# Head 1's retrieval in six parts between the first dot products, with the row-number step at slot 7

## The chip, the core and the metric

The kernel runs on one core of one Trainium2 chip. The metric is device time in microseconds (us) of one execution, as the median of several. A core has five engines, each with its own instruction stream: PE (matmuls), DVE (vector work), ACT (activations and copies), POOL (here: gathers by index, issued as DMAs) and SP (plain DMAs). They meet through semaphores only. All DMAs of the core share 16 DMA engines.

## What is computed

One layer over 1,024 tokens of width 1,024, all in float32. The front (projection, sliding-window attention, a state-space scan, chunked attention, output projection) gives the residual `h`. Behind it comes a retrieval of single-neuron experts, and a gated embedding at the end:

```
h = h + concatenate([y_a, y_b, y_c]) @ w_out
h = h + peer_ffn(rmsnorm(h, ffn_norm), w_query, sub_keys, peer_u, peer_v)
h = h + sigmoid(rmsnorm(h, ple_norm) @ w_gate) * (p @ w_proj)

peer_ffn(u):                       # 8 heads, 16 experts of 16,384 for each
  q  = (u @ w_query) split by head into two halves
  sc = q @ sub_keys                # 2 x 128 scores a head
  top_s, top_i = top_k(sc, 16)     # of each half
  best_s, pos  = top_k(all 256 sums of the two sides, 16)
  idx   = the expert's row number; gates = softmax(best_s)
  act   = gelu(u . peer_u[idx]) * gates
  out   = sum over the 128 chosen rows of act * peer_v[idx]
```

## The kernel before

The tokens are eight tiles of 128. For each tile 128 rows of `peer_u` and 128 of `peer_v` are gathered for every token: one gather brings one row of 4 KB to each of 128 partitions. The program counts them in **slots**: slot n stands for gather n of `peer_u` and its dot product, n // 128 is the tile, n // 16 the head within all tiles (written k or kk). So slots 0 to 15 need head 0 of tile 0, slots 16 to 31 head 1.

`whole_program` (line 403) writes one list of steps, and every engine walks through it and does its own part of each step. First comes `before_slots`: the front of tiles 0 and 1 and `first_tile` (line 272). Then, for each slot, `slot_steps(n)` (line 308), and behind it the steps that `beside_slots` (line 368) puts at that slot: the second tile's queries (`second_tile`, line 283, at the slots of `SECOND_AT` = 0, 3, 4, 6, 7, 8, 9) and the fronts of the later groups of two tiles, spread by a table of costs (`PACE`). An engine never takes a step before the one ahead of it in its own list, so a wait holds up all that is behind it.

The steps of this case:

- `("top", k, i)`, i from 0 to 5, on DVE: the retrieval of head k in six parts (function `top`): best sixteen of either side (0, 1), the 256 sums (2), their best sixteen (3), the positions taken apart (4), the row numbers (5). Part 5 counts up `idx_full`, for which POOL waits, and `best_full`.
- `("g_exp", k)` on ACT, the exponential of the sixteen best sums; `("g_norm", k)` on DVE, reciprocal and product, which give the gates. They are needed when 32 slots are weighed (`weigh`, slot 35 for the first).
- `("slot", n)`: on DVE the dot product of gather n (`dot`, line 1894); on POOL `gather_u(n)` and, from slot 8 (`FIRST_V`) to 16, one `gather_v` a slot; the next one goes out at slot 53. The `peer_u` ring has seven places, so `gather_u(n)` waits for dot n - 7. The `peer_v` ring has nine.
- `("rows", m)`: PE turns the row numbers of two heads into the order in which values are summed (`rows_of_values`, by the helper at line 2369), ACT copies them as integers into `idx_v` (line 1399). The first `gather_v` of each 32 waits for this copy. `rows` 0 stands at slot 1.
- `("n2", t, n)`: norm of tile t ahead of its queries. ACT squares, sums and takes the root (lines 1360, 1109), DVE the reciprocal (`inverse`, line 1605), in one step. ACT's scaled copy of a query (`scaled_query`, line 1168) waits for it.
- `("o_add", t, c)` on DVE (line 1805) adds half c of the output projection to `h`; PE's `("n2_t", t, c)` (line 2344) turns that half afterwards. `("p1", t, u, half)` on PE is half of query unit u of tile t (line 2105), `q_t` and `q_s` turn it and multiply it by the keys (lines 2351, 2359).

A `peer_u` row and a `peer_v` row pass through the same DMA engines as the weights of the fronts: SP loads a weight block of 1 MB as soon as PE is through with the block that is three before it.

Of the kernel before, what the change touches and what calls it, by code (L numbers as in the profile page):

```python
# [101 lines left out]
def tiles_of(g):  # L102
    return range(g * GT, g * GT + GT)
# [104 lines left out]
def own_o(t, *parts):  # L208

    steps = [("o1", t, c, part) for c, part in parts or o_order(t // GT)[6 if t >= GT else 2:]]  # L210
    if t >= GT:
        return steps
    return [st for step in steps for st in [step] + [("o_add", *step[1:3])] * (step[3] == 3)]


def query_steps(g, units):
    out = []
    for u in units:
        if g and u == 0:
            first, second = ([("p1", t, u, half) for half in range(2)] for t in tiles_of(g))  # L220
            even, odd = tiles_of(g)
            out += first[:1] + [("n2_t", even, 1), ("n2", even, 1), ("o_add", odd, 1)] + second[:1] + [("n2_t", odd, 1), ("hold", even), ("n2", odd, 1)] + first[1:] + second[1:]
        else:
            out += project(g, f"q{u}")
        if u == QUERY_UNITS - 2 and g + 1 < GROUPS:
            out = out[:-2] + [("n1", g + 1)] + out[-2:]
        if u == QUERY_UNITS - 1 and g + 1 < GROUPS:
            out = out[:-2] + [("n1_r", g + 1)] + out[-2:]
        out += [(st, t, u) for st in ("q_t", "q_s") for t in tiles_of(g)]
    return out  # L230
# [37 lines left out]
def turned_norm(t):  # L268
    return [("n2_t", t, half) for half in range(2)]


def first_tile():

    first, first_keys = query_of(0, 0)
    second, second_keys = query_of(0, 1)
    tops = [[("top", k, i) for i in range(6)] for k in range(2)]
    out = first[:1] + turned_norm(0)[1:] + [("n2", 0, 1)] + [("y_t", "b", 1, half) for half in range(2)]
    out += first[1:] + [("un", 0)] + first_keys + own_o(1, (1, 0)) + tops[0] + [("g_exp", 0)] + tops[1] + [("g_norm", 0)]
    out += own_o(1, (1, 1), (0, 2)) + second[:1] + own_o(1, (0, 3)) + second[1:]
    return out + second_keys[:1] + own_o(1, (1, 2)) + second_keys[1:] + [("g_exp", 1)]  # L280


def second_tile():

    first, first_keys = query_of(1, 0)
    second, second_keys = query_of(1, 1)
    last = own_o(1, (1, 3))
    return [last[:1], last[1:], turned_norm(1) + [("n2", 1, 1)] + first, first_keys[:1] + second[:1], first_keys[1:],
            second[1:], second_keys]


# [5 lines left out]
def norm_no(t):  # L297
# [7 lines left out]
            n2_t=1.2, q_t=1.2, q_s=1.2)  # L305


def slot_steps(n):

    t, h, s = n // KK, n // TOPK % PH, n % TOPK  # L310
    out = [("slot", n)]
    k, at = divmod(n - TOP_AT, TOPK)
    k += 2
    if 2 <= k < TILES * PH and 0 <= at <= 10 and at % 2 == 0:
        out.append(("top", k, at // 2))
    if 2 <= k < TILES * PH and at == 15:
        out.append(("g_exp", k))
    if 2 <= k - 1 < TILES * PH and at == 4:
        out.append(("g_norm", k - 1))
    if n == 1:  # L320
        out.append(("g_norm", 1))
    if t < LAST and h == 6 and s == 8 and through_hbm(t + 1):
        out.append(("un_in", t + 1))
    if n < SEQ and n % PART == PART - 1:
        out.append(("gelu", n // PART))
    if t < LAST and h == PH - 1 and s == TOPK - 1:
        out.append(("un", t + 1))
    if PART < n <= SEQ + 3 and n % PART == 3:
        out.append(("weigh", n // PART - 1))
    done = n - P - BEHIND  # L330
    if done % P == 0 and done >= 0:
        out.append(("add", done // P))
    row = n + 3 - BEHIND
    if 0 <= row < SEQ and row % (EDGE * Q) == 0:
        out.append(("spread", row // (EDGE * Q)))
    return out
# [31 lines left out]
def beside_slots():  # L368

    todo = {}  # L370

    def put(n, step):
        todo.setdefault(n, []).append(step)

    late = query_steps(0, [2, 3])
    for n, steps in zip(SECOND_AT, second_tile()):
        for step in steps:
            put(n, step)
    for i, step in enumerate(late):
        put(18 + 8 * i // len(late), step)  # L380
    for g, (begin, end) in zip(range(1, GROUPS), FRONT_SPANS):
        steps = front_steps(g) + query_steps(g, range(QUERY_UNITS))
        cost = np.cumsum([PACE.get(st[0], 0.2) for st in steps])
        n, first, last = begin, slot_time(begin), slot_time(end)
        for step, c in zip(steps, cost):
            while n < end - 1 and slot_time(n + 1) < first + (last - first) * c / cost[-1]:
                n += 1
            put(n, step)
    put(FRONT_SPANS[-1][1], ("g_load",))
    put(1, ("rows", 0))  # L390
    for m in range(1, TILES * PARTS):
        put(m * PART + 25, ("rows", m))
    for m in range(TILES * PARTS):
        put(m * PART + PART + 6, ("w_turn", m))
    for t, n in enumerate(GATE_AT):
        for i, step in enumerate(gate_steps(t)):
            put(n + (4 if n < SEQ else 6) * i, step)
    for i, step in enumerate(step for step in gate_steps(LAST) if not needs_sum(step)):
        put(SLOTS - 24 + 4 * i, step)
    return todo  # L400
# [1160 lines left out]
def vector_program(nc, dve, k):  # L1561
# [242 lines left out]
        h = k.h_of(g * GT + lt)[:, c * UNIT:(c + 1) * UNIT]  # L1804
        tt(h, ps, h, ALU.add).then_inc(copied_, 1)

    def n2(t, n):
        inverse(k.n2_root, t + 1, k.rs[:, t:t + n], k.n2_rs)

    def n2_t(t, half):  # L1810
# [133 lines left out]
    for step in whole_program(LATER["DVE"]):  # L1944
        kind, *at = step
        if kind == "n1_r":
            for lt, t in enumerate(tiles_of(at[0])):
                inverse(k.n1_root, t + 1, k.ms[:, lt:lt + 1], k.n1_rs)
            if at[0] == 0:
                make_a_bias()  # L1950
        elif kind == "n1_t" and not by_scalar("n1_t", at[0]):
            n1_t(*at)
        elif kind == "p_sum":
            square_sums(*at)
            if step == ("p_sum", 0, "akv"):
                make_c_bias()
            elif step == ("p_sum", 0, "aq"):
                scale_gains()
        elif kind == "hnorm":
            head_roots(*at)  # L1960
        elif kind == "a_s":
            a_s(*at)
        elif kind == "a_e":
            a_sinks(*at)
        elif kind == "a_o":
            a_o(*at)
        elif kind == "c_bias":
            far_bias(*at)
        elif kind == "c_s":
            c_s(*at)  # L1970
        elif kind == "c_o":
            c_o(*at)
        elif kind == "x_conv":
            x_conv(*at)
        elif kind == "dt_soft":
            dt(*at)
            dt_soft(*at)
        elif kind == "dt_end":
            dt_end(*at)
        elif kind == "cs":  # L1980
            cs(*at)
        elif kind == "y_n":
            inverse(k.yn_root, at[0] + 1, k.ms[:, 2:6], k.yn_rs)
        elif kind == "b_turn":
            b_turn(*at)
        elif kind == "b_cb":
            b_cb(*at)
        elif kind == "b_off":
            b_off(*at)
        elif kind == "b_diag":  # L1990
            b_diag(*at)
        elif kind == "b_state":
            b_state(*at)
        elif kind == "z_gate":
            z_gate(*at)
        elif kind == "b_n":
            t, n = at
            inverse(k.bn_root, norm_no(t) + 1, k.ms[:, 6 + t % GT:6 + t % GT + n], k.bn_rs)
        elif kind == "y_t" and not by_scalar("y_t", at[1]):
            y_t(*at)  # L2000
        elif kind == "o_add":
            t, c = at
            o_half(t // GT, c, t % GT)
        elif kind == "n2":
            n2(*at)
        elif kind == "n2_t" and not by_scalar("n2_t", at[0]):
            n2_t(*at)
        elif kind == "top":
            top(*at)
        elif kind == "g_norm":  # L2010
            g_norm(*at)
        elif kind == "un":
            keep_un(*at)
        elif kind == "slot" and at[0] < SEQ:
            dot(*at)
        elif kind == "weigh":
            weigh(*at)
        elif kind == "add":
            add_values(*at)
        elif kind == "g_root":  # L2020
            inverse(k.g_root, at[0] + 1, k.g_ms[:, 0:1], k.g_rs)
        elif kind == "g_t" and not by_scalar("g_t", at[0]):
            g_t(*at)
        elif kind == "g_out":
            g_out(*at)
# [578 lines left out]
```

## Time and profile before

| | us |
|---|---|
| median of 3 runs | 3267.0 (3263.21 to 3267.14) |
| the profiled execution | 3262.15 |
| its span, first to last instruction | 3260.4 |
| PE busy | 2376.6 (73%) |
| DVE busy | 2170.8 (67%) |
| POOL busy | 1964.9 (60%) |
| ACT busy | 874.7 (27%) |
| DMA | 1,267 MB, mean 389 GB/s |

The page counts an engine as busy while it executes; waiting on a semaphore is idle time. A row of the timeline says when an instruction started, how long it took, and in brackets how long its engine had been idle before it and what ended that. The DMA rows say how many bytes moved in a stretch. One slice of the page is 81.5 us, so what happens in the first 300 us of the program is better read from stretches that are cut to it.

### The profile page before, as it was taken

The numbers are of one execution on the slowest core, as the hardware profiler recorded it, in microseconds if no ns is written. First come the engines' busy times: TensorE is split into PE (matmuls) and PEld (weight loads), VectorE is DVE, ScalarE is ACT, GpSimd is POOL, SyncE is SP. The second block draws the span as 40 slices with busy tenths as digits, with TensorE's granted clock in tenths as the row PEclk, the third lists the DMA queues.
The fourth block names the chain that finished last, engine by engine and source line by source line (L and its number), as shares of the span: only waits on it lengthen the run. The fifth ranks groups of instructions, "written<-read, shape, count | busy, mean of one in ns | idle before, by whom it ended". The sixth has DMA issues, their size and how long they took to land.

```text
span 3260.4 us, 34198 instructions
## 1 busy us (share of the span) xinstructions
PE 2376.6 (73%) x11010; PEld 1157.4 (35%) x11010; DVE 2170.8 (67%) x5268; ACT 874.7 (27%) x2248; POOL 1964.9 (60%) x2064
## 2 busy tenths in 40 slices
PE   8999897878888778778778777768765545555446
PEld 4754455433343445333333545233321111111111
DVE  1345878876565887695566778695657776777750
ACT  3452333342222233331222333331211111111100
POOL 0003466766556667676656657676657777777764
PEclk9999998898998877869889888868887767777768
DMA  5346999999999999999999999999999999999995
GB/s 197 134 182 234 397 420 419 417 418 398 421 420 421 420 419 410 420 403 421 420 420 421 418 393 417 420 400 421 421 419 419 419 419 419 419 419 419 420 412 236
DMA packets 332297, 1267.11 MB, mean 389 GB/s; under 512 B 37289, under 2 KB 43601, under 8 KB 313433
## 3 DMA queue, kind: packets, MB, share of 16 engines
q0 software_dynamic: 294912, 1073.87, 81.1%
q1 hardware_dynamic: 37208, 191.05, 14.6%
q8 instruction: 91, 1.49, 0.2%
q14 instruction: 86, 0.70, 0.1%
HBM read 1256.22 MB, written 12.09 MB: 389 GB/s over the span
## 4 chain that ended last, share of the span: by engine, by line
DMA 29%; POOL 14%; PE 12%; DVE 6%; issue 6%; ACT 0%; POOLq 0%; SPq 0%; DVEq 0%; ACTq 0%
DMA v_ring<-peer_v,idx_v 17%; DMA u_ring<-peer_u,idx_u 9%; POOL v_ring L1081 6%; POOL u_ring L1064 6%; PE ps L2400 5%; DVE u_ring L1894 3%; DMA front<-peer_u,idx_u 3%; PE ps L2091 2%; POOL front L1081 2%; POOL front L1064 1%; PE ps L2224 1%; PE ps L2306 1%; PE ps L2320 1%; DMA front<-c_bias_all 1%; PE ps L2192 1%
## 5 line engine op out<-in xcount | busy, mean ns | idle before, releaser
L1894 DVE CUSTOM_DVE_ANT_0 u_ring<-u_ring,ps 128x1024 f32<-128x1024 f32 x920 | 1108.6, 1218 | 531.0 <-DMA u_ring<-peer_u,idx_u 524.7
L1064 POOL DMA_INDIRECT u_ring<-peer_u,idx_u x920 | 881.6, 958 | 650.5 <-DVE idx_u L1864 270.4
L1081 POOL DMA_INDIRECT v_ring<-peer_v,idx_v x924 | 884.1, 957 | 535.3 <-PE ps L2400 283.2
L2400 PE MATMUL ps<-v_ring,spread 128*32 128x512 f32 x3696 | 708.6, 840 | 653.4 <-DMA v_ring<-peer_v,idx_v 578.3
L2400 PEld LDWEIGHTS ps<-v_ring,spread 128*32 128x32 f32 x3696 | 140.9, 134 | 970.0 <-issue 968.4
L2091 PE MATMUL ps<-front 128*128 128x512 f32 x864 | 383.3, 599 | 0.0
L2091 PEld LDWEIGHTS ps<-front 128*128 128x128 f32 x864 | 162.1, 191 | 219.5 <-issue 219.1
L2400 PE MATMUL ps<-front,spread 128*32 128x512 f32 x400 | 131.5, 877 | 110.1 <-DMA v_ring<-peer_v,idx_v 87.2
L2224 PE MATMUL ps<-front 128*128 128x256 f32 x768 | 184.9, 395 | 2.1 <-DVE soft L1716 2.1
L1894 DVE CUSTOM_DVE_ANT_0 front<-front,ps 128x1024 f32<-128x1024 f32 x104 | 126.4, 1219 | 72.4 <-DMA front<-peer_u,idx_u 70.8
L2224 PEld LDWEIGHTS ps<-front 128*128 128x128 f32 x768 | 147.5, 198 | 56.7 <-issue 36.7
L1405 ACT ACTIVATE front<-ps,consts 128x128 f32<-128x128 f32 x256 | 70.4, 387 | 340.0 <-PE ps L2344 152.6
L2320 PE MATMUL ps<-front 128*128 128x512 f32 x320 | 144.0, 606 | 0.0
L1081 POOL DMA_INDIRECT front<-peer_v,idx_v x100 | 96.5, 965 | 39.7 <-issue 28.4
L2433 PE MATMUL ps<-front 128*128 128x512 f32 x256 | 116.8, 610 | 3.7 <-DVE front L1925 3.7
L1064 POOL DMA_INDIRECT front<-peer_u,idx_u x104 | 98.4, 946 | 31.7 <-issue 24.7
L2192 PE MATMUL ps<-front 64*128 64x128 f32 x480 | 81.1, 328 | 26.5 <-DVE c_neg L1687 13.2
L2320 PEld LDWEIGHTS ps<-front 128*128 128x128 f32 x320 | 61.2, 195 | 87.8 <-issue 87.7
L2306 PE MATMUL ps<-front 128*128 128x512 f32 x192 | 86.6, 607 | 0.0
L2192 PEld LDWEIGHTS ps<-front 64*128 64x128 f32 x480 | 69.7, 227 | 45.3 <-issue 40.6
L1894 DVE DVE_READ_ACCUMULATOR2_ANT dots<- 128x1 f32 x1024 | 84.6, 83 | 0.0
L1687 DVE CUSTOM_DVE_ANT_0 front<-ps,front 128x640 f32<-128x640 f32 (+2 forms) x64 | 41.4, 655 | 61.9 <-PE ps L2192 47.5
(278 smaller groups left out, 3209.2 us busy)
## 6 DMA issues: line engine op xcount, KB each, us to landing
front<-weight_blocks SPq DMA_DIRECT2D x135, 1024.0 KB, 7.7
v_ring<-peer_v,idx_v POOLq DMA_INDIRECT x924, 14.4
u_ring<-peer_u,idx_u POOLq DMA_INDIRECT x920, 14.2
front<-x SPq DMA_DIRECT2D x14, 512.0 KB, 7.5
front<-c_bias_all SPq DMA_DIRECT2D x32, 192.0 KB, 5.7
front<-keys_turned SPq DMA_DIRECT2D x4, 1024.0 KB, 11.8
v_ring<-weight_blocks SPq DMA_DIRECT2D x4, 1024.0 KB, 5.5
front<-ple_w_gate SPq DMA_DIRECT2D x1, 4096.0 KB
```

Of the source, the lines that this page charges most:

```text
L1064: nc.gpsimd.indirect_dma_start(row, None, io["peer_u"][0], bass.IndirectOffsetOnAxis(ap=k.idx_u[:, t % 2, j:j + 1], axis=0)).then_inc(here ...
L1081: nc.gpsimd.indirect_dma_start(row, None, io["peer_v"][0], bass.IndirectOffsetOnAxis(ap=k.idx_v[:, m % 2, column:column + 1], axis=0)).the ...
L1405: act_fn(dst[:, c, :], ps[:, c * P:(c + 1) * P], ACT.Copy, scale=gains[:, c:c + 1]).then_inc(copied_, 1)
L1687: nc.vector.tensor_tensor_reduce(out=k.c_logits_of(o)[:, 0:n], in0=ps[:, 0:n], in1=k.c_bias[:, i % 2, C_KEYS - n:], scale=1.0, scalar=-NEG ...
L1894: nc.vector.tensor_tensor_reduce(out=row, in0=row, in1=k.un_ps, scale=1.0, scalar=0.0, op0=ALU.mult, op1=ALU.add, accum_out=k.dots[:, t % ...
L2091: last = mm(ps, k.uT[:, half * WCH + c, cols(t)], w[:, c, :], start=(half == 0 and c == 0), stop=(half == 1 and c == WCH - 1))
L2192: last = mm(ps[:, n * P:(n + 1) * P], k.qT_c[side, i // 2, cols(t)], k.kT_c[side, i // 2, kt % 6, :], start=True, stop=True)
L2224: last = mm(ps[:, 0:NG], w[:, j, c % 2 * P:(c % 2 + 1) * P], k.uT[:, j, :], start=(j == 0), stop=(j == DCH - 1))
L2306: last = mm(ps, k.uT[:, half * WCH + c, cols(t)], w[:, c, :], start=(half == 0 and c == 0), stop=(half == 1 and c == WCH - 1))
L2320: last = mm(ps, k.yT[:, k.o_chunks[part] + j, cols(t)], w[:, j, :], start=(part == 0 and j == 0), stop=(part == 3 and j == WCH - 1))
L2400: last = mm(k.acc_ps[32 * j:32 * j + 32, half * 512:(half + 1) * 512], centres[:, at:at + 32], row[:, half * 512:(half + 1) * 512], start= ...
L2433: last = mm(ps[:, half * 512:(half + 1) * 512], k.fT[:, c, :], k.wg[:, c, half * 512:(half + 1) * 512], start=(c == 0), stop=(c == DCH - 1))
```

## The change

Head 1's retrieval is taken out of `first_tile` and its six parts are put behind the dots of slots 0 to 5. With it move: `g_exp` of head 1 from the end of `first_tile` to slot 6; `g_norm` of head 0 from `first_tile` to slot 2, of head 1 from slot 1 to slot 9; `rows` 0 from slot 1 to slot 7. The step `n2` is split: ACT keeps it, DVE's reciprocal gets a step of its own (`n2_i`), which in tile 1 stands at slot 6 where `n2` stands at slot 4, and in later groups a few steps behind `n2`. The new steps count in the planner's costs, so that steps of later groups slide by up to about a slot.

```diff
@@ query_steps
-            out += first[:1] + [("n2_t", even, 1), ("n2", even, 1), ("o_add", odd, 1)] + second[:1] + [("n2_t", odd, 1), ("hold", even), ("n2", odd, 1)] + first[1:] + second[1:]
+            out += first[:1] + [("n2_t", even, 1), ("n2", even, 1), ("o_add", odd, 1)] + second[:1] + [("n2_t", odd, 1), ("n2_i", even, 1), ("hold", even), ("n2", odd, 1)] + first[1:] + [("n2_i", odd, 1)] + second[1:]
@@ first_tile
-    tops = [[("top", k, i) for i in range(6)] for k in range(2)]
-    out = first[:1] + turned_norm(0)[1:] + [("n2", 0, 1)] + [("y_t", "b", 1, half) for half in range(2)]
-    out += first[1:] + [("un", 0)] + first_keys + own_o(1, (1, 0)) + tops[0] + [("g_exp", 0)] + tops[1] + [("g_norm", 0)]
+    tops = [("top", 0, i) for i in range(6)]
+    out = first[:1] + turned_norm(0)[1:] + [("n2", 0, 1), ("n2_i", 0, 1)] + [("y_t", "b", 1, half) for half in range(2)]
+    out += first[1:] + [("un", 0)] + first_keys + own_o(1, (1, 0)) + tops + [("g_exp", 0)]
     out += own_o(1, (1, 1), (0, 2)) + second[:1] + own_o(1, (0, 3)) + second[1:]
-    return out + second_keys[:1] + own_o(1, (1, 2)) + second_keys[1:] + [("g_exp", 1)]
+    return out + second_keys[:1] + own_o(1, (1, 2)) + second_keys[1:]
@@ second_tile
-    return [last[:1], last[1:], turned_norm(1) + [("n2", 1, 1)] + first, first_keys[:1] + second[:1], first_keys[1:],
+    return [last[:1], last[1:], turned_norm(1) + [("n2", 1, 1)] + first, [("n2_i", 1, 1)] + first_keys[:1] + second[:1], first_keys[1:],
@@ slot_steps
-    if n == 1:
-        out.append(("g_norm", 1))
+    if n < 6:
+        out.append(("top", 1, n))
+    if n in (2, 9):
+        out.append(("g_norm", n // 9))
+    if n == 6:
+        out.append(("g_exp", 1))
@@ beside_slots
-    put(1, ("rows", 0))
+    put(7, ("rows", 0))
```

DVE, from the last part of head 0's retrieval on; `row_f`, `idx_u` and `negbest` are that part, `ISA u_ring,dots` with the row behind it is one dot product. Line numbers behind line 320 are four higher in the changed kernel. Before, head 1's retrieval follows (its first rows are shown):

```order
L1863 SCALAR_TENSOR_TENSOR row_f<-halves 128x16
L1864 CAST idx_u<-row_f 128x16
L1865 TENSOR_SCALAR negbest<-best 128x1
L1818 MAX top<-scores 128x8
L1819 MAX_INDEX top_i<-top,scores 128x8
L1820 MATCH_REPLACE scores<-top,scores 128x128
L1821 MAX top<-scores 128x8
L1822 MAX_INDEX top_i<-top,scores 128x8
```

and now an addition (`tile_io<-ps,tile_io`) and dot 0 stand there, and one part of the retrieval between two dots:

```order
L1867 SCALAR_TENSOR_TENSOR row_f<-halves 128x16
L1868 CAST idx_u<-row_f 128x16
L1869 TENSOR_SCALAR negbest<-best 128x1
L1809 TENSOR_TENSOR tile_io<-ps,tile_io 128x512
L1898 ISA u_ring,dots<-u_ring,ps 128x1024
L1898 ISA dots 128x1
L1822 MAX top<-scores 128x8
L1823 MAX_INDEX top_i<-top,scores 128x8
L1824 MATCH_REPLACE scores<-top,scores 128x128
L1825 MAX top<-scores 128x8
L1826 MAX_INDEX top_i<-top,scores 128x8
L1898 ISA u_ring,dots<-u_ring,ps 128x1024
```

The addition and the dots have moved ahead of head 1's retrieval, and `idx_u` of head 1 stands six dots further on.

PE, where tile 1's last output matmuls and its queries stand; `row_f` is the row-number step, the transposes of `tile_io` belong to tile 1's norm. Before:

```order
L2333 MATMUL ps<-v_ring,front 128x512 x4
L2369 MATMUL ps<-ident,row_f 32x32 x4
L2344 MATMUL ps<-ident,tile_io 128x128 x8
L2105 MATMUL ps<-front 128x512 x4
L2105 MATMUL ps<-v_ring,front 128x512 x4
L2351 MATMUL ps<-ident,front 128x128 x4
L2105 MATMUL ps<-front 128x512 x4
L2359 MATMUL ps<-front 128x128 x4
L2105 MATMUL ps<-front 128x512 x4
```

and in the changed kernel:

```order
L2337 MATMUL ps<-v_ring,front 128x512 x4
L2348 MATMUL ps<-ident,tile_io 128x128 x8
L2109 MATMUL ps<-front 128x512 x4
L2109 MATMUL ps<-v_ring,front 128x512 x4
L2355 MATMUL ps<-ident,front 128x128 x4
L2109 MATMUL ps<-front 128x512 x4
L2363 MATMUL ps<-front 128x128 x4
L2373 MATMUL ps<-ident,row_f 32x32 x4
L2109 MATMUL ps<-front 128x512 x4
```

The row-number step has moved behind `q_s` of tile 1, unit 0 (`MATMUL ps<-front 128x128`), past three halves of query projections. Nothing else changes places there.

ACT, the same place; `idx_v` is the copy of the row numbers, `gexp` the exponential, `scores` the copy behind `q_s`. Before:

```order
L1377 ACTIVATE scores<-ps 128x512
L1383 ACTIVATE gexp,gsum<-best,negbest 128x16
L1399 ACTIVATE idx_v<-ps 128x32
L1405 ACTIVATE front<-ps,consts 128x128 x8
L1360 ACTIVATE front,rs<-tile_io 128x1024
L1109 ACT_TABLE_LOAD
L1109 ACTIVATE rs<-rs,eps 128x1
L1168 ACTIVATE front<-ps,rs 128x512
L1371 ACTIVATE front<-ps 128x512
L1377 ACTIVATE scores<-ps 128x512
```

and in the changed kernel:

```order
L1381 ACTIVATE scores<-ps 128x512
L1409 ACTIVATE front<-ps,consts 128x128 x8
L1364 ACTIVATE front,rs<-tile_io 128x1024
L1113 ACT_TABLE_LOAD
L1113 ACTIVATE rs<-rs,eps 128x1
L1172 ACTIVATE front<-ps,rs 128x512
L1387 ACT_TABLE_LOAD
L1387 ACTIVATE gexp,gsum<-best,negbest 128x16
L1375 ACTIVATE front<-ps 128x512
L1381 ACTIVATE scores<-ps 128x512
L1403 ACTIVATE idx_v<-ps 128x32
```

The exponential and the copy of the row numbers have moved behind tile 1's norm, and the exponential has a table load ahead of it.

## Rows read from the trace of the kernel before

**Rows 1.** The page: busy shares of the engines, and GB/s in 40 slices of 81.5 us.

```profile
PE 2376.6 (73%) x11010; PEld 1157.4 (35%) x11010; DVE 2170.8 (67%) x5268; ACT 874.7 (27%) x2248; POOL 1964.9 (60%) x2064
...
GB/s 197 134 182 234 397 420 419 417 418 398 421 420 421 420 419 410 420 403 421 420 420 421 418 393 417 420 400 421 421 419 419 419 419 419 419 419 419 420 412 236
```

**Rows 2.** The page: DMA queue 0 over the span: packets, MB, share of 16 engines.

```profile
q0 software_dynamic: 294912, 1073.87, 81.1%
```

**Rows 3.** POOL in order of time: start us, us, what, [idle before <- what ended it].

```profile
275.87 1.09 POOL L1064 DMA_INDIRECT u_ring<-peer_u,idx_u  x1 [270.43 <-DVE idx_u L1864]
...
283.51 1.23 POOL L1064 DMA_INDIRECT u_ring<-peer_u,idx_u  x1 [0.30 <-issue]
288.19 0.94 POOL L1064 DMA_INDIRECT u_ring<-peer_u,idx_u  x1 [3.45 <-DVE dots L1894]
289.44 0.94 POOL L1064 DMA_INDIRECT u_ring<-peer_u,idx_u  x1 [0.30 <-DVE dots L1894]
295.43 0.94 POOL L1081 DMA_INDIRECT v_ring<-peer_v,idx_v  x1 [5.05 <-ACT idx_v L1399]
296.67 0.94 POOL L1064 DMA_INDIRECT u_ring<-peer_u,idx_u  x1 [0.30 <-DVE dots L1894]
```

**Rows 4.** DVE in order of time, from head 1's retrieval to tile 1's norm.

```profile
275.56 0.28 DVE L1818 MAX8 top<-scores 128x8 f32<-128x128 f32 x1
...
285.77 0.15 DVE L1869 RECIPROCAL gsum<-gsum 128x1 f32<-128x1 f32 x1
...
286.71 1.21 DVE L1894 CUSTOM_DVE_ANT_0 u_ring<-u_ring,ps 128x1024 f32<-128x1024 f32 x1
...
300.37 0.16 DVE L1605 RECIPROCAL rs<-rs 128x1 f32<-128x1 f32 x1 [3.75 <-ACT rs L1109]
```

**Rows 5.** PE in order of time, 278 to 309 us.

```profile
278.43 3.60 PE L2333 MATMUL ps<-v_ring,front 128*128 128x512 f32 x8
...
294.59 0.31 PE L2369 MATMUL ps<-ident,row_f 128*32 128x32 f32 x8
...
308.57 1.05 PE L2359 MATMUL ps<-front 128*128 128x128 f32 x8
```

**Rows 6.** ACT in order of time, 294 to 310 us.

```profile
294.96 0.20 ACT L1399 ACTIVATE idx_v<-ps 128x32 uint32<-128x32 f32 x1 [2.82 <-PE ps L2369]
...
298.75 1.28 ACT L1109 ACT_TABLE_LOAD   x1
...
303.90 0.69 ACT L1168 ACTIVATE front<-ps,rs 128x512 f32<-128x512 f32 x1 [3.56 <-PE ps L2105]
...
309.67 0.60 ACT L1377 ACTIVATE scores<-ps 128x512 f32<-128x512 f32 x1 [3.73 <-PE ps L2359]
```

**Rows 7.** Stretches: from:to us, length, busy us (x) by engine, PEclk, DMA share, GB/s.

```profile
286.00:295.40 9.40, 9.16 (x40) 4.82 (x40) 6.26 (x14) 1.86 (x6) 1.87 (x2) 1.00 0.65 230
...
298.00:313.00 15.00, 14.22 (x42) 6.52 (x40) 9.81 (x23) 4.19 (x7) 11.34 (x13) 1.00 1.02 413
...
276.00:313.00 37.00, 34.82 (x111) 16.29 (x109) 26.46 (x72) 9.11 (x22) 22.09 (x24) 1.00 0.85 312
```

**Rows 8.** SP's DMA issues in order of time, 294 to 309 us.

```profile
294.74 0.80 SPq L867 DMA_DIRECT2D front<-x  x2
...
300.46 0.33 SPq L861 DMA_DIRECT2D front<-weight_blocks  x1
...
308.77 0.33 SPq L861 DMA_DIRECT2D front<-weight_blocks  x1
```

**Rows 9.** Stretches in which DVE is full and DMA is not.

```profile
360.00:380.00 20.00, 17.01 (x59) 10.94 (x60) 19.55 (x45) 5.11 (x16) 10.34 (x12) 0.92 0.89 325
...
730.00:760.00 30.00, 17.69 (x73) 6.44 (x74) 29.40 (x67) 11.84 (x18) 22.57 (x22) 0.72 0.97 354
...
2150.00:2205.00 55.00, 28.56 (x149) 12.08 (x146) 52.70 (x116) 23.45 (x61) 42.27 (x42) 0.70 1.00 391
```

**Rows 10.** DVE in order of time, the norm of tile 2.

```profile
841.84 0.16 DVE L1605 RECIPROCAL rs<-rs 128x1 f32<-128x1 f32 x1 [4.11 <-ACT rs L1109]
```

More of the change, by code:

```diff
@@ L1805, in o_half, with n2_inverse @@
         tt(h, ps, h, ALU.add).then_inc(copied_, 1)
-    def n2(t, n):
+    def n2_inverse(t, n):
         inverse(k.n2_root, t + 1, k.rs[:, t:t + n], k.n2_rs)
@@ L2003, in vector_program @@
             o_half(t // GT, c, t % GT)
-        elif kind == "n2":
-            n2(*at)
+        elif kind == "n2_i":
+            n2_inverse(*at)
         elif kind == "n2_t" and not by_scalar("n2_t", at[0]):
```

## The prediction, made before the change was run

> **What bounds the kernel now.** I read the page's busy shares first, then its slices, then the DMA rate over time. No engine is full: PE 73%, DVE 67%, POOL 60% [rows 1]. The row of GB/s is the one that says something: 134 to 234 in the first four slices, then 393 to 421 from the fifth to the one before last, mostly 420 [rows 1]. 1073.87 MB of the traffic is the gathers on the software queue [rows 2], 1,024 slots times two tables, so 2,048 gathers of 0.524 MB. From about 298 us to about 3,230 us the kernel is as long as its bytes divided by 420 GB/s. Such a stream cannot catch up: whatever the DMA engines did not carry while dry is added at the end. So I price the change in bytes not moved while the stream starts, not in engine time.
>
> The start, in order. DVE finishes head 0's row numbers at 275.6 and POOL issues its first gather at 275.87 [rows 3, 4]; call these gathers u0, u1 and so on, one per slot. The ring of seven is full when u6 has been issued (283.51 + 1.23 = 284.7). DVE spends 275.56 to 285.77 on head 1's retrieval, so the first dot product, which frees the first place, begins only at 286.71, and u7 goes out at 288.19, u8 after it at 289.44 [rows 3, 4]. The next item in POOL's program is v0, the first value row. It waits for the row numbers in value order, which PE turns at 294.59 and ACT copies at 294.96; v0 starts at 295.43 after 5.05 us of waiting [rows 3, 5, 6]. DMA carried 230 GB/s from 286 to 295.4, and 413 from 298 on [rows 7].
>
> **Part 1, the retrieval of head 1 between dots.** DVE loses the block of 285.77 - 275.56 = 10.2 us ahead of the dots and gets the same instructions behind dots 0 to 5. Nothing is added or removed. The first thing after head 0 is now the addition of an output half whose matmuls start at 278.43 and take 3.6 us [rows 5], so DVE waits until 282.0, adds (0.7) and begins dot 0 at 282.7, which ends at 283.9. Its data is there: u0 has then been on its way for 7 us, and the seven gathers need 1.25 us each at 420 GB/s. u7 is no longer held by the dot but by POOL itself, 284.7 + 0.3 = 285.0, 3.2 us earlier than 288.19. u8 waits for dot 1 (283.9, then the first of the six parts, 10.2 / 6 = 1.7 as an estimate, then 1.2: 286.8) and goes out at 287.1, 2.3 us earlier. That is the gain of the change.
>
> DVE's further course: 282.0 + two additions 1.4 + six dots 7.3 + retrieval 10.2 + gates 0.4 = 301.3 for the second set of row numbers, instead of 285.7. PE's matmuls for the second addition end at 294.6, when DVE gets to it, so they add nothing.
>
> **Part 2, the row-number step at slot 7.** The step needs both heads' row numbers. On PE it now stands behind the scores of tile 1, unit 0, not ahead of tile 1's transposes. PE is busy nearly without a break here, so its place alone sets its time: the scores begin at 308.57 and take 0.9 us, so the turn is at 309.5 instead of 294.59 [rows 5]. The row numbers of 301.3 are no limit; even with head 1 finished at 285.7 the turn would stand there. ACT first copies those scores (309.67, 0.60 long) and then the row numbers, at about 310.2 [rows 6]. POOL follows 0.47 us after the start of that copy, as before (295.43 - 294.96), so v0 goes out at 310.7, **15.3 us later**.
>
> Who is queued behind it: everything on POOL. u9 stands behind v0 in program order (296.67 in the trace, [rows 3]), so between 288.2 and 310.7 POOL issues nothing, though dots 2 to 8 free places for u9 to u15. DVE does dots 6 to 8 and then stands from about 305 until u9, issued at 311.9, has landed.
>
> **What that costs in bytes.** From 276 to 313 us the kernel moved 312 GB/s x 37 us = 11.5 MB [rows 7]. In the new order that stretch holds nine gathers, 4.72 MB; the two x tiles that SP issues at 294.74, 1.05 MB; and the two weight blocks of 300.46 and 308.77, 2.10 MB [rows 8]. I take these SP loads as unmoved, since PE frees their places and PE's times don't change. Sum 7.87 MB, and the stream is full again from about 313 (it took 295.4 to 298 before). Missing: 11.54 - 7.87 = 3.67 MB, at 420 GB/s **8.7 us**. The 3.2 and 2.3 us of part 1 are in this number: both gathers have landed by 313 either way.
>
> Bounds: at most the whole 15.3 us, if what flows in the gap bought nothing. At least 8.7 - 4.5 = 4.2 us, if the stretch from 360 to 380 us, where DMA runs at only 325 GB/s [rows 9] and leaves 95 x 20 = 1.9 MB or 4.5 us unused, takes a part over. I take 8.7: in that stretch DVE is busy 19.55 of 20 us with dots and retrieval, and it meets the same work with the same ring however late it comes.
>
> **Part 3, exponential and reciprocals.** The exponential of head 1 moves behind the square root of tile 1's norm, so ACT loads a table ahead of it and another ahead of the next square root: two more loads of 1.28 us [rows 6]. The first falls after the scaled copy of 303.90, ends near 305.9 and delays the next copy to 306.4; PE asks for it only at 308.57. Zero, while 2 us of cover hold. The gates of head 1 wait for slot 9 and are first needed at slot 35. Zero. The reciprocal of tile 1's norm now follows dot 6, at 302.6; ACT wants it at 303.90 [rows 6]. Zero, with 1.3 us of cover. Its wait of 3.75 us at 300.37 [rows 4] goes, but what is late next is u9, 10 us later. In the three later groups the same split removes one wait of 4.11 us, at 841.84 [rows 10], and a shorter one. The slice there, the eleventh, shows 421 GB/s [rows 1]: zero.
>
> The planner's costs gain a few entries, so front steps of later groups slide by at most about a slot against the dots. Zero in the mean, 3 us either way: the crowded stretches of groups 1 and 3, at 354 and 391 GB/s [rows 9], cost (66 x 30 + 29 x 55) / 420 = 8.5 us together, and a third of it is what I let them change.
>
> **A rule beside the rows.** Of the first seven gathers, issued under head 1's retrieval, the last took 1.23 us and the first 1.09, where 0.94 is usual [rows 3]. The Trainium skill (SBUF — State Buffer, SBUF: two separate sides) says that a VectorE operation in a two-port mode locks GpSimd out, so that descriptors of a POOL-issued DMA are written only when it ends. By that rule interleaving takes casts and scalar operations from under these issues and gives back some 0.4 us, a sum of 8.3; by the rows of the other issues at 0.94 it gives nothing.
>
> **Rivals.** (a) *The gap is partly taken over* by the stretch of 360 to 380 us, as bounded above: +4.2, 3271. For it: DMA has room there. Against it: DVE has none. (b) *The restart is worse.* PE does not wait for slots before tile 2, so during the delay it frees about one more 1.05 MB block, whose load is then mixed into the full stream, and DMA is idle later when it would have been useful: 2.5 us more, 11.2, 3278. For it: SP's loads follow PE [rows 8]. Against it: it is one block at most, since PE itself then waits for work of slot 26. The Trainium skill (DMA: Bandwidth & Descriptors, Queues, rings and completion order) says that each DMA engine takes turns between the queues that have work. By that a block does not wait behind the backlog of gathers, which speaks for this case; no row here shows the turns. (c) *Not slower*: the shifted plan thins the crowded stretches of groups 1 and 3, where DVE is busy 29.4 of 30 and 52.7 of 55 us and DMA starves [rows 9]. It pays 8.5 us when all of it goes, and decides from 8.7: 3267; with (a) as well, 3263. The slices below 420 lose some 28 us in all [rows 1], so a plan that is luckier throughout would pass -6.5. For it: both stretches hold additions and norms that the edit touches. Against it: it removes no DVE work, and the waits that it removes lie elsewhere. (d) *The change doesn't do what it says*: the order shows it done, so no chance.
>
> **How the numbers follow.** The profiled execution took 3262.15 us, 4.9 under the median of 3267.0. The sum against it is 3270.9; carried to the median, 3275.7, or 0.27%. About 0.2% (6.5 us) is what a measurement of this kernel can tell from no change. Chances: forecast (6.5 to 11 us) 0.52, (b) 0.18, (a) 0.20, (c) 0.10, half of it for the luckier plan. So slower 0.52 + 0.18 = 0.70, same 0.20 + 0.05 = 0.25, faster 0.05. The range leaves out (c) and the far end of (b): 3267 to 3284.
>
> **What would show it.** Dot 0 at about 282.7, u7 at 285.0, u8 at 287.1; the turn of row numbers on PE at 309.5 and v0 at 310.7, with POOL idle some 22 us before it; 213 GB/s from 276 to 313; a slot late in the program later by 8 to 9 us; DMA at 420 GB/s otherwise. I am wrong if v0 goes out before 305, if SP's loads fill the gap, or if the difference at slot 30 is gone by slot 60. If the gap is there and the end is not later, (a) or (c) holds, and the rates of 360 to 380 and of the crowded stretches tell which.

## The result, and the profile of the changed kernel

| | kernel before | changed kernel |
|---|---|---|
| median of 9 runs each, us | 3267.14 (3263.21 to 3271.23) | **3278.14** (3272.11 to 3279.76) |
| the profiled execution | 3262.15 | 3272.11 |
| its span | 3260.4 | 3270.4 |

The ratio of the changed kernel to the one before is 1.0026, with an interval of 1.0018 to 1.0035. That is 8.5 us slower (5.9 to 11.4). The medians differ by 11.0 us and the two profiled executions by 10.0.

The page's busy shares and its GB/s in slices, of the changed kernel, answer [rows 1]:

```profile
PE 2370.2 (72%) x11010; PEld 1157.3 (35%) x11010; DVE 2169.6 (66%) x5268; ACT 877.9 (27%) x2250; POOL 1960.3 (60%) x2064
...
GB/s 197 133 181 190 387 415 420 418 417 410 421 421 421 420 419 403 420 394 421 421 420 421 420 419 412 420 396 417 420 420 419 420 419 419 419 419 419 420 414 236
```

Every engine does the same work. ACT has two more instructions, the two table loads. The fourth and fifth slices have lost, 190 and 387 for 234 and 397. Of the later ones some have lost 4 to 9 GB/s and the tenth and twenty-fourth have won, 410 for 398 and 419 for 393.

POOL in order of time:

```profile
284.81 0.94 POOL L1068 DMA_INDIRECT u_ring<-peer_u,idx_u  x1 [0.30 <-issue]
287.24 0.94 POOL L1068 DMA_INDIRECT u_ring<-peer_u,idx_u  x1 [1.49 <-DVE dots L1898]
310.32 0.93 POOL L1085 DMA_INDIRECT v_ring<-peer_v,idx_v  x1 [22.15 <-ACT idx_v L1403]
311.56 0.94 POOL L1068 DMA_INDIRECT u_ring<-peer_u,idx_u  x1 [0.30 <-issue]
```

These are u7, u8, v0 and u9, and answer [rows 3]: u7 and u8 are earlier (288.19 and 289.44 before), v0 is 14.9 us later, and POOL has issued nothing for 22 us. PE's turn of the row numbers and ACT's copy of them, ahead of it:

```profile
308.28 1.05 PE L2363 MATMUL ps<-front 128*128 128x128 f32 x8
309.26 0.30 PE L2373 MATMUL ps<-ident,row_f 128*32 128x32 f32 x8
...
309.86 0.19 ACT L1403 ACTIVATE idx_v<-ps 128x32 uint32<-128x32 f32 x1
```

DVE, which has nothing to do with the delay of v0:

```profile
282.76 1.21 DVE L1898 CUSTOM_DVE_ANT_0 u_ring<-u_ring,ps 128x1024 f32<-128x1024 f32 x1
...
300.74 0.17 DVE L1868 CAST idx_u<-row_f 128x16 uint32<-128x16 f32 x1
...
319.70 1.22 DVE L1898 CUSTOM_DVE_ANT_0 u_ring<-u_ring,ps 128x1024 f32<-128x1024 f32 x1 [15.25 <-DMA u_ring<-peer_u,idx_u]
```

Dot 0 begins at 282.76, head 1's row numbers (the cast) are ready at 300.9, 8.4 us before PE turns them. After dot 8 DVE waits 15.25 us for u9 to land.

The stretches of [rows 7] and the one behind them, with the columns explained there; the last number is GB/s:

```profile
286.00:295.40 9.40, 8.86 (x32) 4.74 (x32) 8.53 (x27) 1.65 (x4) 0.94 (x1) 1.00 0.60 237
298.00:313.00 15.00, 14.22 (x49) 6.58 (x48) 6.34 (x14) 5.58 (x11) 2.07 (x3) 1.00 0.52 180
276.00:313.00 37.00, 34.82 (x111) 16.53 (x109) 21.01 (x58) 10.41 (x24) 10.62 (x12) 1.00 0.63 217
313.00:333.00 20.00, 18.19 (x66) 9.75 (x66) 9.11 (x27) 8.62 (x15) 15.12 (x17) 1.00 1.00 396
```

The front of the program was the same in both and the delay begins behind it: 217 GB/s for 312 over the 37 us, of which the stretch from 298 to 313 fell from 413 to 180.

**A common clock for all kernels.** The execution of each kernel starts its first gather somewhere between 275.9 and 281.1 us. What stands ahead of it is the same but for the reciprocal that is a step of its own in some, and executions of both kinds lie early and late, so this is a difference between executions. Below, times of the start are therefore counted from the first gather (275.87 before, 275.97 in the changed kernel), and the length of a kernel is its span less the first gather: 2984.5 before, 2994.4 changed. The last gather of the program, a value row, shows the same shift of 10.7:

```profile
3222.27 0.94 POOL L1081 DMA_INDIRECT v_ring<-peer_v,idx_v  x1 [0.30 <-issue]
```

in the kernel before, and in the changed kernel

```profile
3233.06 0.94 POOL L1085 DMA_INDIRECT v_ring<-peer_v,idx_v  x1 [0.31 <-issue]
```

### The profile page after: what moved, and what is told of

It is laid out like the page before. It is cut to its first block, busy times and chain, and to the rows that moved or that the text cites. A ratio compares the mean times of both kernels' runs of the same rounds, so it can differ in the third digit from the quotient of the medians.

```text
span 3270.4 us, 34202 instructions
## 1 busy us (share of the span) xinstructions
PE 2370.2 (72%) x11010; PEld 1157.3 (35%) x11010; DVE 2169.6 (66%) x5268; ACT 877.9 (27%) x2250; POOL 1960.3 (60%) x2064
## 4 chain that ended last, share of the span: by engine, by line
DMA 40%; PE 28%; POOL 14%; DVE 9%; issue 7%; ACT 1%; POOLq 0%; DVEq 0%; SPq 0%; ACTq 0%
DMA v_ring<-peer_v,idx_v 26%; DMA u_ring<-peer_u,idx_u 12%; PE ps L2404 8%; POOL v_ring L1085 6%; POOL u_ring L1068 6%; PE ps L2095 6%; DVE u_ring L1898 5%; PE ps L2228 2%; PE ps L2337 2%; PE ps L2324 1%; PE ps L2310 1%; DMA front<-peer_u,idx_u 1%; PE ps L2085 1%; PE ps L2302 1%; PE ps L2109 1%
```

## The experiments

Each kernel was timed in five rounds against the kernel before, on one chip with it. Theory G says that the loss is made of the gathers that queue behind v0, so that the place of the row-number step and of the first `gather_v` in the programs decides. Theory R says that it comes from the rest of the change: head 1's retrieval between the dots, the norm in two steps, the shifted plan.

**The row-number step alone.** On the kernel before:

```diff
-    put(1, ("rows", 0))
+    put(7, ("rows", 0))
```

> The kernel before with one edit: the row-number step (rows 0) at slot 7 instead of slot 1. Head 1's retrieval, the exponential and the norm stay as before. Theory G (the gap: POOL's u9 and all behind it wait for v0, and the DMA engines run dry): v0 near 310.5 us, the stream short by about as much as in the changed kernel, so 9 to 12 us slower than before. Theory R (the rest of the change, i.e. the interleaved retrieval with its later gates, the table loads and the shifted plan, is what costs): within 2 us of before.

Measured: 3278.73 us for 3267.48, ratio 1.0034 (1.0021 to 1.0046). This one line gives 11.1 us (6.9 to 15.0), no less than the whole change. POOL's v0 and the 37 us from the first gather, in this kernel:

```profile
310.34 0.94 POOL L1081 DMA_INDIRECT v_ring<-peer_v,idx_v  x1 [19.83 <-ACT idx_v L1399]
...
275.99:312.99 37.00, 34.82 (x111) 16.56 (x109) 21.51 (x59) 9.20 (x23) 10.98 (x12) 1.00 0.64 218
```

v0 at the same time as in the changed kernel, though head 1's retrieval ends as early as before, and 218 GB/s for the changed kernel's 217. So the retrieval between the dots does not cause the loss, and its earlier u7 and u8 bring no more bytes by the end of the 37 us. The intervals of the two ratios overlap, so whether the rest of the change gives back a part of the 11.1 us can't be told from these times.

**The value gathers behind the row gathers.** On the changed kernel, so that u9 to u16 stand ahead of v0 in POOL's program:

```diff
-FIRST_V = 8
+FIRST_V = 16
```

> The changed kernel with one edit: the first nine value gathers stand at slots 16 to 24 of POOL's program instead of 8 to 16, so that u9 to u15 no longer stand behind v0. Same work. Theory G: u9 goes out near 290 us instead of 311.6, about 11 MB move from 276 to 313 us instead of 8.0, and the time is within 3 us of before, 8 to 11 us faster than the changed kernel. Theory R: 8 to 11 us slower than before, as the changed kernel.

Measured: 3268.76 us, ratio 1.0004 (0.9995 to 1.0013). The loss is gone, and v0 is as late as ever:

```profile
290.37 0.94 POOL L1068 DMA_INDIRECT u_ring<-peer_u,idx_u  x1 [1.46 <-DVE dots L1898]
293.21 1.09 POOL L1068 DMA_INDIRECT u_ring<-peer_u,idx_u  x1 [1.91 <-DVE dots L1898]
...
313.45 0.94 POOL L1085 DMA_INDIRECT v_ring<-peer_v,idx_v  x1 [3.01 <-ACT idx_v L1403]
...
279.10:316.10 37.00, 34.82 (x111) 16.56 (x109) 28.78 (x82) 10.44 (x24) 18.33 (x20) 1.00 0.89 309
```

v0 goes out 34.35 us after the first gather (279.10), in the changed kernel also 34.35. But u9 follows u8 by 2.8 us instead of 24.3, and DMA carries 309 GB/s. G holds in its sharp form: by themselves the late row numbers cost nothing that these runs can tell (1.3 us, from -1.6 to 4.2), they cost by what stands behind them in an engine's program.

**The same loss in doses.** On the changed kernel, `rows` 0 at slot 5 and at slot 9 (`put(5, ("rows", 0))`, `put(9, ("rows", 0))`), and `FIRST_V = 12`:

> The changed kernel with one edit: rows 0 at slot 5 instead of 7, on PE behind the first two halves of tile 1's query projection. Theory G: the turn near 303.5 us, v0 near 304.8, 5.5 us earlier than in the changed kernel, so 5 us of the loss come back: 4 to 7 us slower than before. Theory R: 8 to 11 us slower than before.

> The changed kernel with one edit: rows 0 at slot 9 instead of 7, on PE behind the last scores of tile 1, unit 1. Theory G: v0 near 317.4 us, 7 us later than in the changed kernel; 2.9 MB less one weight block that moves in the gap, 1.9 MB, i.e. 4 to 7 us slower than the changed kernel and 13 to 18 us slower than before. Theory R: 8 to 11 us slower than before.

> The changed kernel with the first nine value gathers at slots 12 to 20, so that u9 to u12 stand ahead of v0 on POOL and only u13 to u15 are held by it. v0 itself stays at 310.3 us. Theory G, with a price per gather: four gathers of 0.524 MB more move in the gap, 2.1 MB or 5.0 us of the loss, so 4 to 7 us slower than before. If it is the lateness of the values and not of the gathers behind them: as the changed kernel, 8 to 11 us slower. If any gap below some length is free: within 2 us of before.

v0 and the first 37 us, of slot 5:

```profile
306.80 0.94 POOL L1085 DMA_INDIRECT v_ring<-peer_v,idx_v  x1 [16.47 <-ACT idx_v L1403]
...
278.11:315.11 37.00, 34.86 (x111) 16.50 (x109) 22.66 (x62) 10.59 (x25) 15.06 (x16) 1.00 0.69 242
```

of slot 9:

```profile
320.22 0.94 POOL L1085 DMA_INDIRECT v_ring<-peer_v,idx_v  x1 [28.86 <-ACT idx_v L1403]
...
279.15:316.15 37.00, 34.62 (x103) 16.33 (x101) 21.01 (x58) 10.52 (x24) 8.61 (x9) 1.00 0.61 214
316.15:336.15 20.00, 18.39 (x73) 9.96 (x74) 4.96 (x15) 8.52 (x16) 12.22 (x13) 1.00 0.85 306
```

and of the changed kernel with `FIRST_V = 12`:

```profile
313.55 0.94 POOL L1085 DMA_INDIRECT v_ring<-peer_v,idx_v  x1 [8.50 <-ACT idx_v L1403]
...
279.19:316.19 37.00, 34.82 (x111) 16.58 (x109) 28.76 (x82) 10.44 (x24) 14.51 (x16) 1.00 0.80 274
```

| kernel | v0 after first gather | later than before | MB short in 37 us | median, us | ratio | slower, us |
|---|---|---|---|---|---|---|
| before | 19.6 | 0 | 4.0 | 3267.1 | 1 | 0 |
| rows at slot 5 | 28.7 | 9.1 | 6.6 | 3274.94 | 1.0020 (1.0011 to 1.0029) | 6.5 |
| changed (slot 7) | 34.35 | 14.8 | 7.5 | 3278.14 | 1.0026 (1.0018 to 1.0035) | 8.5 |
| rows at slot 9 | 41.1 | 21.5 | 7.6, then 2.3 in the next 20 us | 3283.58 | 1.0050 (1.0036 to 1.0064) | 16.3 |
| changed, `FIRST_V` 12 | 34.4 | 14.8 | 5.4 | 3271.37 | 1.0012 (1.0003 to 1.0021) | 3.9 |
| changed, `FIRST_V` 16 | 34.35 | 14.8 | 4.1 | 3268.76 | 1.0004 (0.9995 to 1.0013) | 1.3 |

"MB short" is what lies between the rate of the stretch and 420 GB/s. The rows of slots 5, 7 and 9 give 0.6 to 0.8 us for each us that v0 is later. The changed kernel and its two variants of `FIRST_V` have the same v0 and a loss that falls with the megabytes. Against the kernel before, the five kernels below it are 2.6, 3.5, 5.9, 1.4 and 0.1 MB short, in the order of the table (for slot 9 with the next 20 us, since its v0 falls into them). At 420 GB/s that is 6.2, 8.3, 14.0, 3.3 and 0.2 us, and each lies inside the interval of the measured loss. So the bytes give the size of the loss, and the delay is only how they come about.

Slots 5 and 9 came out as theory G had them. For `FIRST_V = 12` I had expected 4 to 7 us, with 2.1 MB or 5.0 us won back: the 2.1 MB are there, and the loss is 3.9 us (1.0 to 6.9).

**The norm in two steps, alone.** On the kernel before only the `n2_i` parts of the change, with what they do to the plan:

> The kernel before with one part of the change alone: DVE's reciprocal of the second norm as a step of its own (n2_i), at the places that the change gives it, with the planner's costs that follow from it. Theory G (everything is the gap in the stream while v0 is late): within 2 us of before, since the waits that it removes lie where DMA is full or DVE would wait for data next. Theory S (the shifted plan gives or takes a part): 3 us or more either way.

Measured: 3267.34 us for 3268.46, ratio 0.9995 (0.9986 to 1.0004). No difference that can be told. What little it may give is taken up below.

**Can the idle time at the start be had otherwise?** In the changed kernel DVE waits 6.4 us for PE ahead of the first addition (at 282.15). The edit `fill` therefore puts four of the six parts into that wait and only two behind dots, and leaves the row-number step at slot 1. On the kernel before:

```diff
-    ... + tops[0] + [("g_exp", 0)] + tops[1] + [("g_norm", 0)]
+    ... + tops[0] + [("g_exp", 0)] + tops[1][:3] + [("g_norm", 0)] + tops[1][3:4]
...
-    return out + second_keys[:1] + own_o(1, (1, 2)) + second_keys[1:] + [("g_exp", 1)]
+    return out + second_keys[:1] + own_o(1, (1, 2)) + second_keys[1:]
...
+    if n < 2:
+        out.append(("top", 1, 4 + n))
     if n == 1:
+        out.append(("g_exp", 1))
+    if n == 4:
         out.append(("g_norm", 1))
```

> The kernel before with another cut of head 1's retrieval: parts 0 to 3 stay ahead of the first addition, where DVE waits for PE until 282 us in the changed kernel; parts 4 and 5 go behind dots 0 and 1, exponential to slot 1, gates of head 0 between parts 2 and 3, of head 1 to slot 4; rows 0 stays at slot 1. Theory G: dot 0 near 283.3 us, u7 near 285.0 and u8 near 288, but v0 at 295.4 as before, so the two gathers land earlier and nothing follows them: 0 to 2 us faster than before. If early dots alone are what helps: 3 us faster or more.

> The kernel of the last expectation with the first nine value gathers at slots 12 to 20 instead of 8 to 16, so that u9 to u12 stand ahead of v0 on POOL. Theory G: u9 near 290.5 us instead of 296.7, two to three gathers more in flight by 298, i.e. 1.0 to 1.5 MB, 2 to 4 us faster than before. If the start were bound by something else than the supply of gathers: within 1.5 us of before.

> The kernel before with one edit: the first nine value gathers at slots 12 to 20 instead of 8 to 16. Theory G: u9 goes out when dot 2 ends, near 293.7 us instead of 296.7, u10 and u11 behind it by one dot each; about one gather more by 298 us: 0 to 2 us faster than before. It tells apart what the later value gathers and what the new cut of the retrieval give in the kernels beside it.

| kernel | median, us | ratio |
|---|---|---|
| fill | 3267.18 | 0.9996 (0.9987 to 1.0005) |
| fill, `FIRST_V` 12 | 3268.82 | 1.0002 (0.9993 to 1.0011) |
| before, `FIRST_V` 12 | 3266.65 | 0.9994 (0.9985 to 1.0003) |

None can be told from the kernel before. For the second I had expected 2 to 4 us of gain, and that was wrong. With four more `gather_u` ahead of v0, POOL meets two waits that I had not seen, and they stand behind two waits of DVE. POOL and DVE of that kernel:

```profile
299.98 0.94 POOL L1068 DMA_INDIRECT u_ring<-peer_u,idx_u  x1 [4.26 <-DVE dots L1898]
305.11 0.94 POOL L1068 DMA_INDIRECT u_ring<-peer_u,idx_u  x1 [4.20 <-DVE dots L1898]
...
297.88 0.69 DVE L1809 TENSOR_TENSOR tile_io<-ps,tile_io 128x512 f32<-128x512 f32 x1 [3.48 <-PE ps L2337]
...
303.55 0.16 DVE L1609 RECIPROCAL rs<-rs 128x1 f32<-128x1 f32 x1 [3.50 <-ACT rs L1113]
```

The dots that free places for u11 and u12 stand behind an addition that waits for PE and a reciprocal that waits for ACT. v0 slid to 27.3 us after the first gather, and the 37 us carried 312 GB/s, for 311 in the kernel before. An order on POOL that is better for one wait is worse for the next.

**All of it together**, `fill` with the norm in two steps (which removes the second of these waits) and `FIRST_V = 10`:

> Made of what the runs gave: head 1's retrieval cut as in the kernel called fill (parts 0 to 3 in DVE's wait for PE, 4 and 5 behind dots 0 and 1), rows 0 at slot 1 as before, the reciprocal as a step of its own, and the first nine value gathers at slots 10 to 18, so that u9 and u10 go out in POOL's wait for v0 and v0 keeps its time. Theory G: 1.05 MB more by 37 us after the first gather, up to 2.5 us; the split reciprocal leaves 0.5 to 0.8 MB less lost in the first crowded stretch, 1 to 2 us: 2 to 4 us faster than before. If the small gains of the parts are noise: within 1 us.

Measured: 3264.89 us (3262.99 to 3268.45) for 3267.22, ratio 0.9994 (0.9985 to 1.0003). The first 37 us:

```profile
279.25:316.25 37.00, 34.78 (x111) 16.42 (x109) 30.07 (x84) 9.24 (x23) 23.66 (x25) 1.00 0.90 328
```

328 GB/s for 311 is 0.6 MB or 1.4 us, where I had expected 1.05 MB, and the median is 2.3 us lower. Both point the same way, but the interval holds 1, so I don't call it faster.

## Why the prediction was right, and what of it was not

**The total.** The sum said 8.7 us and 3275.7; measured are 8.5 us (5.9 to 11.4) by the ratio and 3278.14 for the median. That alone doesn't set the forecast apart from rival (b), which stood at 11.2 us and 3278. What does is the traces: the gap is there and has the size of the first term, and beside it stand two losses and one gain that the sum had at nothing. In this pair of traces they make 8.3 + 1.1 + 2.8 - 2.4 = 9.8 us, so it is partly luck that the total came out so near to 8.7.

**The times of the steps held.** Predicted and measured: dot 0 at 282.7 and 282.76; u7 at 285.0 and 284.81; u8 at 287.1 and 287.24; head 1's row numbers at 301.3 and 300.9; PE's turn at 309.5 and 309.26; v0 at 310.7 and 310.32; POOL idle some 22 us and 22.15. They held because on each engine only the order had changed, and PE, which fixed the time of the turn, was busy nearly throughout.

**The first term held.** 8.03 MB instead of 7.87 flowed from 276 to 313 (217 and 213 GB/s), 3.5 MB or 8.4 us less than before, where the sum had 8.7. The run with the row-number step alone shows that this was part 2 of the change, and the run with `FIRST_V = 16` that it was the queue behind v0.

**Three things behind it, which the sum had at nothing.** I counted the MB short of 420 GB/s from the first gather on, for the two kernels, from the packets of the traces (a rounded rate times its length can differ by 0.1 or 0.2):

| us after first gather | 37 | 57 | 80 | 110 | 140 | 500 |
|---|---|---|---|---|---|---|
| before | 4.0 | 4.0 | 4.0 | 5.9 | 5.9 | 8.3 |
| changed | 7.5 | 8.0 | 8.0 | 10.7 | 11.0 | 12.4 |
| difference, us at 420 GB/s | 8.3 | 9.5 | 9.4 | 11.3 | 12.2 | 9.8 |

- "The stream is full again from about 313" failed: the 20 us behind it ran at 396 GB/s, not 420 (the last row of the stretches above), which is 1.1 us. The sum had taken the restart of the kernel before as the pattern.
- Rival (b), one more weight block pulled into the full stream, came true in size beside the forecast and not in its place: 2.8 us from +80 to +140, where I had 2.5. That one block is the cause is read from the traces and not shown. The stretch from 80 to 110 us after the first gather, before:

```profile
355.87:385.87 30.00, 23.29 (x77) 13.78 (x76) 29.07 (x78) 10.30 (x33) 15.94 (x17) 0.94 0.94 355
```

and changed:

```profile
355.97:385.97 30.00, 18.16 (x84) 14.79 (x85) 29.17 (x75) 17.70 (x45) 15.76 (x18) 0.71 0.89 330
...
385.97:415.97 30.00, 30.00 (x94) 12.08 (x92) 24.80 (x64) 7.85 (x18) 15.73 (x17) 1.00 1.01 408
```

355 against 330 GB/s with DVE full in both is 0.77 MB, most of the 1.05 MB of one block. SP's loads before, and the reciprocal on DVE (`ms`) that belongs to the first norm of tiles 2 and 3:

```profile
347.16 0.33 SPq L861 DMA_DIRECT2D front<-weight_blocks  x1
368.67 0.33 SPq L861 DMA_DIRECT2D front<-weight_blocks  x1
...
343.45 0.22 DVE L1605 RECIPROCAL ms<-ms 128x1 f32<-128x1 f32 x2
```

and changed, with the waits of ACT and PE:

```profile
347.30 0.33 SPq L865 DMA_DIRECT2D front<-weight_blocks  x1
384.38 0.33 SPq L865 DMA_DIRECT2D front<-weight_blocks  x1
...
357.71 0.22 DVE L1609 RECIPROCAL ms<-ms 128x1 f32<-128x1 f32 x2
...
357.91 2.19 ACT L1131 ACTIVATE front<-front,ms 128x1024 f32<-128x1024 f32 x2 [23.74 <-DVE ms L1609]
...
363.31 1.97 PE L2355 MATMUL ps<-ident,front 128*128 128x128 f32 x8 [16.05 <-ACT front L1172]
```

Up to the load at 347 both kernels load the same blocks within 0.4 us of the same times, since PE is not held by slots. The prediction then had PE wait for work of slot 26. What holds it is this reciprocal, which stands behind dot 22 in DVE's program and has moved from 343.45 to 357.71. ACT waits 23.74 us for it, PE waits 16 us for ACT's next copy, and the next block comes at 384.4 instead of 368.7. In the changed kernel the delay was thus filled with weights (that is in the 8.3) and DMA lacked them later.

The other kernels bear this out in part. In the seven with `FIRST_V = 8`, that load comes at 92.8, 94.3, 95.3, 102.9, 108.4, 109.4 and 116.1 us after the first gather, and the stretch from +80 to +140 is short of 1.9, 2.1, 1.9, 2.6, 3.1, 3.4 and 4.4 MB. But with `FIRST_V = 16` it comes at 89.9 and the same stretch is short of 3.4 MB, so a late block is not the only thing that costs bytes there. No run moves the block alone, and none shows in which order a DMA engine serves the two queues, of which the prediction cited a rule.

- Against these stand 2.4 us given back between +140 and +500. In this stretch the changed kernel loses 1.4 MB and the one before 2.4. The seven kernels that have the split norm and its plan lose 1.4 to 2.1 there, 1.8 in the mean, the five with the old plan 2.1 to 2.7, 2.3 in the mean: some 0.5 MB or 1.2 us of it goes with the plan, the rest is as much as one execution differs from another. The stretch from 730 to 760 us ran at 392 GB/s in the changed kernel for 354 [rows 9]. That of group 3, from 2150 to 2205, did not thin: 388 for 391. So the piece of (c) that thins a crowded stretch came true in one of the two, at about a quarter of the 8.5 us that (c) needed; "zero in the mean, 3 us either way" was a fair bound for it. The timed run of the split norm alone can't tell 1.2 us from none.

The shift of a slot follows this. The start of dot n in the changed kernel, against before:

| slot | 0 | 5 | 8 | 9 | 16 | 28 to 48 | 64 | 100 | 200 | 256 | 500 | 1020 |
|---|---|---|---|---|---|---|---|---|---|---|---|---|
| later by, us | -3.9 | -1.1 | -0.6 | 14.7 | 13.4 | 11.2 | 12.6 | 13.1 | 8.4 | 10.6 | 10.7 | 10.8 |

I had written 8 to 9 us late in the program; it is 10.7 in this pair of executions, and 8.5 (5.9 to 11.4) by the timed ratio. Rival (a), the gap partly taken over by the stretch of 360 to 380, is refuted in these traces. Those 20 us alone did move more, 346 GB/s for 325, but the 30 us around them moved less, and the shift does not shrink there, it grows.

**The edits taken as nothing were nothing.** u7 and u8 went out 3.4 and 2.2 us earlier and bought nothing that shows (the run with the row-number step alone moves 218 GB/s without them). The first of ACT's two table loads delayed nothing: ACT's next copy began at 305.91, ahead of PE's scores of 308.28. Nor did the second, at 318.16, or the reciprocals hold PE up: its matmuls at 328.76 stood at 328.63 before.

```profile
304.31 1.28 ACT L1387 ACT_TABLE_LOAD   x1
305.91 0.58 ACT L1375 ACTIVATE front<-ps 128x512 f32<-128x512 f32 x1
```

**The rule beside the rows.** In the changed kernel, where head 1's retrieval no longer lies under the first gathers, u6 took 0.93 us where it took 1.23 before [rows 3]; u0 took 1.09 in both. The rows of POOL and DVE of the kernel with the row-number step alone show what lies under u6:

```profile
283.64 1.24 POOL L1064 DMA_INDIRECT u_ring<-peer_u,idx_u  x1 [0.30 <-issue]
...
283.00 0.34 DVE L1850 CAST pair_f<-pair_i 128x32 f32<-128x32 uint32 x1
283.38 0.69 DVE L1851 TENSOR_TENSOR hot<-pair_f,steps 128x512 f32<-128x512 f32 x1
284.10 0.69 DVE L1854 TENSOR_TENSOR hot<-hot,top_f 128x512 f32<-128x512 f32 x1
```

A longer issue goes with these instructions: 1.23 or 1.24 in four kernels that have them there. The Trainium skill (SBUF — State Buffer, Who interferes with whom) says that a cast can enter a two-port mode, which locks GpSimd out, and that a tensor_tensor with both inputs in SBUF contends only with a GpSimd instruction that reads SBUF and does not stall the writing of descriptors, which it calls inferred. Here the cast had ended 0.3 us before the issue began and the two tensor_tensors lay under it. So the size agrees with the rule as I used it, but a cast was not the cause. Whether the issue of a gather counts as an instruction that reads SBUF, no run shows. Another gather, at 335.81 in the kernel before, had the cast and the first of the two tensor_tensors under it and took 0.94. It stays open, and is worth 0.3 us.

**Still open.** The profiled execution of the changed kernel with `FIRST_V = 12` is 8.3 us longer than that of before from the first gather on, though 3.9 us in the timed runs; the traces of single executions differ by some us late in the program, so the split of a few us between the stretches above is not firmer than that.

## What to carry to other kernels

Where a stream of transfers sets the time, price a moved step in bytes that are not issued while it is late: find the first in-order engine on which something waits for it, count what is queued behind that wait, and see when places in its buffers come free. Moving the waiting instruction behind its independent neighbours can be worth as much as making its input early (here 3268.8 against 3278.1 us with the input just as late), until the new neighbours meet waits of their own. Look also at which other traffic keeps running in the gap: what it loads ahead may be missing later, when the stream could have carried it.

## What the runs showed of the hardware

- POOL issues one gather of 0.524 MB every 1.24 us (0.94 and a gap of 0.30, as from 310.32 to 311.56), which is 423 GB/s. DMA showed at most 420 to 422 in long stretches. So neither the issuer nor the stream has much room to catch up after a gap, and the shift of 11.2 us at slots 28 to 48 was still 10.8 at slot 1020.
- Right behind the gap the changed kernel moved 396 GB/s for 20 us, with POOL issuing without a pause in the rows and a DMA share of 1.00: the DMA engines were occupied, and moved less. The kernel with the row-number step alone had 385 in these 20 us. The kernel with `FIRST_V = 16`, whose POOL had never stopped for long, had 418 at a share of 1.02:

```profile
316.10:336.10 20.00, 18.19 (x66) 9.72 (x66) 15.82 (x38) 8.59 (x15) 15.12 (x17) 1.00 1.02 418
```

I had not expected the stretch behind a dry spell to be so far from full, and no row shows why it is.
- The first gather comes at 275.87 in the kernel before and at 279.26 in the one with `FIRST_V = 12`, whose front is the same, and the span is 4.5 us longer. Over all kernels here it comes between 275.87 and 281.13. Two spans of a kernel of this length can be compared to some 5 us, and their stretches only when they are cut from a common event.
